# A router whose 20 columns become the stationary operand: one inference step of a hybrid decoder

## The chip, the cores and the metric

The program runs on one core of one Trainium2 chip. The metric is the device time of the whole program in microseconds (us); lower is better. Three executions of the kernel before took 1443.45, 1437.07 and 1435.70 us, median 1437.07 us. All that follows concerns TensorE (PE in the profile), ScalarE (ACT), VectorE (DVE) and, at the edge, the queue of SyncE (SP), which issues the DMAs.

## The reference, cut to what matters

One layer: token mixing, cross-attention, a hierarchical mixture of experts, and a final norm. 1024 prompt tokens and 8 sample tokens go through, 1032 rows of 1024 numbers. The part in question is the router: each normalised token is multiplied with 4 group columns and 16 expert columns.

```python
def hier_moe(h, r_g, r_gb, r_e, r_eb, w_gate, w_up, w_down):
    xt = h.reshape(-1, D_MODEL)
    g_logits = (xt @ r_g).astype(jnp.float32) + r_gb.astype(jnp.float32)
    g_idx = jnp.argmax(g_logits, axis=-1)
    ...
    e_logits = jnp.einsum('nd,gde->nge', xt, r_e).astype(jnp.float32) + r_eb.astype(jnp.float32)
    e_sel = jnp.take_along_axis(e_logits, g_idx[:, None, None], axis=1)[:, 0]
    top_v, top_i = lax.top_k(e_sel, TOP_K_INNER)
    ...
```

The router's 20 logits of a token thus are one product of 1024 x 20 numbers, in full float32, and everything of the experts waits for all of them.

## The kernel before, in words

Every engine has its program written out by hand, in the order of a shared list; semaphores tie them together. The 1032 tokens are 9 tiles: tiles 0 to 7 of 128 tokens, tile 8 of 8 tokens. After the cross-attention's output projection comes the third norm stage, where the change lies. The list holds one entry per tile, and what is called *turn t* here is what each engine does at entry t.

PE in turn t: `backward(t+1)` (line 1046) turns the projection's output of the next tile to token rows, 8 transposes into two banks of G1; `forward(t)` (line 1039) turns the normalised rows of tile t back to feature columns, 8 transposes; then `router(t-1)` (line 1059), 8 float32 matmuls that sum over the 1024 features. In each of them the stationary operand is 128 features x 128 tokens of `h3T`, the moving one 128 features x 20 columns of `rw`, and the output lies in bank 0 of `G[t % 2]`, tokens on partitions. Each float32 matmul stands in the trace as two records, so a router call is 16 records. In the last turn (t = 8) PE does forward(8), router(7) and router(8).

DVE in turn t: reciprocal, the scaled row (line 1656), then the residual sum of the next tile (line 1637), which needs backward(t+1) and the DMA that brought the tile's rows back from `d_x1`, then a small mean (line 1648).

ACT in turn t: the square of tile t+1 (line 1393, needs the residual), the root (line 1424), then `late(t)`: the copy of forward(t)'s output to `h3T` (line 1404), and the copy of the logits of tile t-2 into the table `L` (line 1407). The last turn copies the remaining three.

SP writes each tile's residual and normalised rows to DRAM and loads the tile after next.

Two semaphores matter: `r_mm` counts router calls done, `r_L` counts logit tiles copied out. router(u) writes the bank that router(u-2) used, so it waits until `r_L` has reached u-1 (line 1057). After all 9 tiles DVE adds the bias (line 681) and works out the routing tables; the experts follow.

Of the kernel before, what the change touches and what calls it, by code (L numbers as in the profile page):

```python
# [22 lines left out]
P = 128  # L23


def build(nc, x_prompt, x_sample, state_conv, state_gla, cache_mem_k, cache_mem_v, mem_prompt,
# [9 lines left out]
    TILES = NT + 1  # L36
# [22 lines left out]
    rows = [P] * NT + [DB]  # L59
# [60 lines left out]
    for n in range(2 * KB, at[("cc", 0)]):  # L120
        order.append(("block", n))
        k, i = kinds[n]
# [42 lines left out]
    with ctx:  # L165
        def sb(name, shape, dt=F32):
            return ctx.enter_context(nc.sbuf_tensor(name, shape, dt))
# [36 lines left out]
        ident = sb("ident", [P, P])  # L204
# [8 lines left out]
        rw = sb("rw", [P, KB, 20])  # L213
# [46 lines left out]
        h3T = [region("zb", i * D, D).rearrange("p (k n) -> p k n", k=KB) for i in range(2)]  # L260


        G = [pb("G0", [P, 3, 512]), pb("G1", [P, 3, 512])]
# [17 lines left out]
        gs_in gs_bc gs_kv gs_a gs_sn gs_o gs_sq gs_ms gs_rt so_ev so_tr gs_out yg_done ys_hi ys_lo  # L281
        mk_in mv_in s_mm s_mx s_e s_p s_tr s_pT s_pv s_pvhi s_pvlo
        kc_in0 kc_in1 vc_in0 vc_in1 q_tr q_ev q_bc q_sc q_t2 q_mx q_ex q_pn q_t3 q_pT q_o q_ohi q_olo
        r_mm r_L r_ge r_gexp r_d r_dexp r_M r_rank r_slot r_tab iota_rdy r_seq l_tr l_ids
        wt_in0 wt_in1 wt_in2 wt_rdy moe_done xg_in0 xg_in1 tx_done hT_rdy gu_done sg_done hid_done ht_done hidT_rdy y_rdy y_out0 y_out1 xg_z
        c_x0 c_x1 c_in0 c_in1 c_in2 c_in3 c_y c_sq c_ms c_rt c_h c_out0 c_out1 c_out2 a_ch d_ch g_ch""".split()
        s = {n: sem(n) for n in names}
# [120 lines left out]
        tab_id = sb("tab_id", [P, NE], I32)  # L408
        tab_end = sb("tab_end", [P, NE], I32)
        tab_last = sb("tab_last", [P, 2], I32)  # L410
        tab_pairs = sb("tab_pairs", [P, 1], I32)
        posi = sb("posi", [P, P], I32)
        ridx = sb("ridx", [P, STEPS], I32)
# [595 lines left out]
        def _(pe):  # L1009
# [40 lines left out]
            def router(t):  # L1050

                j = nseq[2 * TILES + t]
                pe.wait_ge(s["nlo_done"], MB + j + 1)
                if t == 0:
                    pe.wait_ge(s["const_in"], N_CONST)
                if t >= 2:
                    pe.wait_ge(s["r_L"], t - 1)
                for k in range(KB):
                    ins = pe.matmul(G[t % 2][0:rows[t], 0, 0:20], h3T[j % 2][:, k, 0:rows[t]], rw[:, k, :],  # L1059
                                    start=(k == 0), stop=(k == KB - 1))  # L1060
                ins.then_inc(s["r_mm"], 1)

            pe.wait_ge(s["ident_rdy"], 1)
            for what, i in order:
# [20 lines left out]
                elif what == "memout":  # L1085
                    wait_free(pe, 2 * KB - 1)
                    for o, src in enumerate((mkT_w, mvT_w)):
                        for m in range(MB):
                            if o * MB + m >= 1:
                                pe.wait_ge(s["mem_tm_ev"], o * MB + m)  # L1090
                            for k in range(KB):
                                ins = pe.transpose(back[:, k // 4, (k % 4) * P:(k % 4 + 1) * P],
                                                   src[:, k, m * P:(m + 1) * P], ident[:, :])
                            ins.then_inc(s["mem_tm_tr"], 1)
                elif what == "norm":
                    j, stage, t = nseq[i], i // TILES, i % TILES
# [9 lines left out]
                    if stage == 2:  # L1106
                        if t >= 1:
                            router(t - 1)
                        if t == TILES - 1:
                            router(t)  # L1110
                elif what == "st":
                    pe.wait_ge(s["nlo_done"], MB + TILES)
                    pe.wait_ge(s["st_in"], 16)
                    for k in range(CB):
                        ins = pe.transpose(T[:, 1, k * 2 * DB:(k + 1) * 2 * DB], strow[:, k * P:(k + 1) * P],
                                           ident[0:2 * DB, 0:2 * DB])
                    ins.then_inc(s["st_tr"], 1)
                elif what == "us":
                    pe.wait_ge(s["u_used"], CB)
                    pe.wait_ge(s["a_sq"], NT)  # L1120
                    for k in range(CB):
                        ins = pe.transpose(T[0:2 + DB, 0, k * P:(k + 1) * P], uend[:, k, :], ident[:, :])
                    ins.then_inc(s["us_tr"], 1)
                elif what == "gate":
                    wait_read(pe, at[("lr", 0)])
                    pe.wait_ge(s["const_in"], N_CONST)
                    for b in range(QB):
                        u = use_z(b)
                        pe.wait_ge(free[grp[u]], cnt[u])
                        for c in range(NCH):  # L1130
                            ins = pe.matmul(G[grp[u]][:, c, 0:CH], gup[:, b * P:(b + 1) * P],
                                            lrT[:, c * CH:(c + 1) * CH], start=True, stop=True)
                        ins.then_inc(s["big_done"], 1)
                elif what == "vT":
# [5 lines left out]
                    for t in range(NT):  # L1140
                        ins = pe.transpose(T[:, t // 4, (t % 4) * P:(t % 4 + 1) * P],
                                           feat[:, i, t * P:(t + 1) * P], ident[:, :])
                    ins.then_inc(s["v_tr"], 1)
                    if i == VB - 1:
                        pe.wait_ge(s["vt_ev"], VB)
                        for k in range(VB):
                            ins = pe.transpose(T[0:DB, 0, k * P:(k + 1) * P], feat[:, k, SEQ:COLS], ident[:, :])
                        ins.then_inc(s["v_tr"], 1)
                elif what == "ga":
                    t = i  # L1150
# [9 lines left out]
                    for q in range(2):  # L1160
                        for k in range(QB):
                            ins = pe.matmul(T[:, q, k * P:(k + 1) * P], kT[q * DK:(q + 1) * DK, k, c0:c0 + P],
                                            qT[q * DK:(q + 1) * DK, k, c0:c0 + P], start=True, stop=True)
                    ins.then_inc(s["a_mm"], 1)
                elif what == "gk":
                    t = i
# [4 lines left out]
                    for k in range(QB):  # L1171
                        ins = pe.transpose(X[:, 0, k * P:(k + 1) * P], zT[:, k, t * P:(t + 1) * P], ident[:, :])
                    ins.then_inc(s["a_kd"], 1)
                elif what == "gd":
                    t = i
                    pe.wait_ge(s["a_kdt"], t + 1)
                    for c in range(2):
                        for h in range(HEADS):
                            r0, k = (h % 2) * DK, h // 2
                            ins = pe.matmul(X[r0:r0 + DK, 1 + c, k * DV:(k + 1) * DV],  # L1180
                                            kdt[t % 2][c * CHUNK:(c + 1) * CHUNK, h * DK:(h + 1) * DK],
                                            vtm[c * CHUNK:(c + 1) * CHUNK, t, h * DV:(h + 1) * DV],
                                            start=True, stop=True)
                    ins.then_inc(s["a_ds"], 1)
                elif what == "go":
                    t, c0 = i, i * P
                    pe.wait_ge(s["a_cp"], t + 1)
                    pe.wait_ge(s["a_S"], t + 1)
                    for q in range(2):
                        for k in range(QB):  # L1190
# [3 lines left out]
                            for c in range(2):  # L1194
                                a0 = k * P + c * CHUNK
                                ins = pe.matmul(T[:, q, a0:a0 + CHUNK], S[q * DK:(q + 1) * DK, (2 * t + c) % 4, k, :],  # L1196
                                                qe[q * DK:(q + 1) * DK, k, c0 + c * CHUNK:c0 + (c + 1) * CHUNK],
                                                start=False, stop=(c == 1))
# [13 lines left out]
                elif what == "gso":  # L1212
                    pe.wait_ge(s["gs_sn"], 1)
                    for q in range(2):
                        for k in range(QB):
                            for b in range(DB):
                                ins = pe.matmul(T[:, q, k * DB + b:k * DB + b + 1], S0[q * DK:(q + 1) * DK, k, b, :],
                                                qT[q * DK:(q + 1) * DK, k, SEQ + b:SEQ + b + 1], start=True, stop=True)
# [6 lines left out]
                elif what == "sq":  # L1225
                    wait_free(pe, at[("mq", KB - 1)])
                    for k in range(KB):
                        ins = pe.transpose(back[0:DB, k // 4, (k % 4) * P:(k % 4 + 1) * P], feat[:, k, SEQ:COLS], ident[:, :])
# [88 lines left out]
        def _(act):  # L1317
# [78 lines left out]
            def late(i):  # L1396

                j, stage, t = nseq[i], i // TILES, i % TILES
                f, r = MB + j, rows[t]
                if stage == 2:  # L1400
                    act.wait_ge(s["fwd_done"], f + 1)
                    if t >= 2:
                        act.wait_ge(s["r_mm"], t - 1)
                    act.copy(h3T[j % 2][:, :, 0:r], fwd[f % 2].rearrange("p a (k n) -> p (a k) n", n=P)[:, :, 0:r]).then_inc(s["nlo_done"], 1)
                    for u in ([t - 2] if t >= 2 else []) + ([TILES - 2, TILES - 1] if t == TILES - 1 else []):
                        act.wait_ge(s["r_mm"], u + 1)
                        act.copy(L[0:rows[u], u, :], G[u % 2][0:rows[u], 0, 0:20]).then_inc(s["r_L"], 1)
                else:
                    if stage == 0 and t < MB:
                        act.wait_ge(s["big_done"], 2 * KB)  # L1410
                    if stage == 1 and t == 0:
                        act.wait_ge(s["big_done"], use(at[("out", KB - 1)]) + 1)
                    evac_fwd(f, t, t * P, r)
# [13 lines left out]
            for what, i in order:  # L1427
# [24 lines left out]
                elif what == "gate":  # L1452
                    act.wait_ge(s["const_in"], N_CONST)
                    for b in range(QB):
                        u = use_z(b)
# [36 lines left out]
                elif what == "go":  # L1492
                    t = i
# [379 lines left out]
```

## Time and profile before

| | |
|---|---|
| three timed runs | 1443.45, 1437.07, 1435.70 us |
| profiled execution, first to last instruction | 1443.6 us |
| PE busy | 1234.4 us, 86% of the span |
| PE share of the chain that ended last | 75% |
| turns 1 to 8 of the third norm stage | about 990 to 1041 us |
| mean granted TensorE clock | 0.895 of full |

The profiled execution has no time of its own listed beside its span; the span alone is 6.5 us over the median of the timed runs. Times in the trace count from the first instruction. "Granted clock" is the share of full speed (2.4 GHz) that TensorE was allowed; it is either 1.0 or 0.5, and a value between is a stretch with both. A record's duration includes its way through the pipeline, and records of one engine overlap: how much of the engine's time one takes is the distance from its start to the next one's. "128\*20 128x128" behind a MATMUL means a stationary operand of 128 rows and 20 columns, and a moving one of 128 rows and 128 columns.

### The profile page before, as it was taken

The numbers are of one execution on the slowest core, as the hardware profiler recorded it, in microseconds if no ns is written. First come the engines' busy times: TensorE is split into PE (matmuls) and PEld (weight loads), VectorE is DVE, ScalarE is ACT, GpSimd is POOL, SyncE is SP. The second block draws the span as 40 slices with busy tenths as digits, with TensorE's granted clock in tenths as the row PEclk, the third lists the DMA queues.
The fourth block names the chain that finished last, engine by engine and source line by source line (L and its number), as shares of the span: only waits on it lengthen the run. The fifth ranks groups of instructions, "written<-read, shape, count | busy, mean of one in ns | idle before, by whom it ended". The sixth has DMA issues, their size and how long they took to land.

```text
span 1443.6 us, 15704 instructions
## 1 busy us (share of the span) xinstructions
PE 1234.4 (86%) x6246; PEld 970.2 (67%) x6247; DVE 458.4 (32%) x741; ACT 347.0 (24%) x547; POOL 52.5 (4%) x66
## 2 busy tenths in 40 slices
PE   5879979999999989869998899997829999979950
PEld 5858978888897989859984345997824444434420
DVE  2632321634534141172116521103460111111128
ACT  3544322111111131242122222213302121211103
POOL 1000000000000000000000000000001111111100
PEclk8989999999999899958996799997559999999985
DMA  7550111101112122052133343105353665567548
GB/s 194 176 177 16 44 44 30 44 16 44 30 46 68 37 75 58 31 189 59 45 132 117 116 148 100 44 1 185 138 192 132 235 221 188 191 231 273 202 160 324
DMA packets 141504, 171.60 MB, mean 119 GB/s; under 512 B 15338, under 2 KB 118010, under 8 KB 140156
## 3 DMA queue, kind: packets, MB, share of 16 engines
q1 hardware_dynamic: 134532, 153.82, 32.7%
q0 software_dynamic: 6912, 16.92, 3.2%
q8 instruction: 45, 0.74, 0.2%
q14 instruction: 15, 0.12, 0.0%
HBM read 145.13 MB, written 33.85 MB: 124 GB/s over the span
## 4 chain that ended last, share of the span: by engine, by line
PE 75%; DVE 10%; ACT 5%; DMA 4%; issue 3%; SPq 3%; POOL 0%; POOLq 0%; DVEq 0%; ACTq 0%
PE G L1011 14%; PE G L1013 13%; PE G L1012 13%; PE G L566 12%; PE G L583 6%; DMA d_x<-arena 2%; PE G L1310 2%; PE G L1266 2%; PE G L1059 1%; PE T L557 1%; PE T L1282 1%; PE T L1196 1%; PE G L1282 1%; DVE arena L829 1%; ACT arena L1393 1%
## 5 line engine op out<-in xcount | busy, mean ns | idle before, releaser
L1011 PE MATMUL G<-act_hi,w_hi 128*128 128x344 f32 (+2 forms) x1304 | 427.3, 328 | 28.6 <-DVE w_lo L1578 8.5
L1012 PE MATMUL G<-act_lo,w_hi 128*128 128x344 f32 (+2 forms) x1304 | 418.3, 321 | 0.0
L1013 PE MATMUL G<-act_hi,w_lo 128*128 128x344 f32 (+2 forms) x1304 | 417.7, 320 | 0.0
L1011 PEld LDWEIGHTS G<-act_hi,w_hi 128*128 128x128 f32 (+1 forms) x1304 | 249.0, 191 | 44.3 <-issue 25.3
L1012 PEld LDWEIGHTS G<-act_lo,w_hi 128*128 128x128 f32 (+1 forms) x1304 | 249.3, 191 | 3.0 <-issue 1.2
L1013 PEld LDWEIGHTS G<-act_hi,w_lo 128*128 128x128 f32 (+1 forms) x1304 | 248.8, 191 | 1.9
L566 PE MATMUL G<-arena 128*128 x384 | 180.2, 624 | 23.4 <-SPq L450 20.7
L1578 DVE TENSOR_TENSOR w_lo<-arena,w_hi 128x1024 fp32r<-128x1024 f32 (+1 forms) x65 | 78.4, 1208 | 324.8 <-ACT w_hi L1325 324.8
L566 PEld LDWEIGHTS G<-arena 128*128 128x128 f32 x384 | 74.8, 200 | 112.8 <-issue 112.8
L1372 ACT COPY arena<-G 128x1032 f32<-128x1032 f32 (+2 forms) x51 | 41.7, 817 | 336.8 <-PE G L1013 336.7
L583 PE MATMUL G<-arena 128*128 x192 | 86.5, 593 | 1.4 <-DVE arena L801 1.4
L1325 ACT CAST w_hi<-arena 128x1024 fp32r<-128x1024 f32 (+1 forms) x65 | 67.3, 1036 | 48.1 <-PE G L1013 43.7
L795 DVE TENSOR_TENSOR arena<-G,arena 128x256 f32<-128x256 f32 x24 | 10.2, 425 | 198.1 <-ACT arena L629 198.1
L515 POOL DMA_INDIRECT arena<-d_h,tidx x24 | 24.5, 1022 | 1093.5 <-issue 1077.8
L583 PEld LDWEIGHTS G<-arena 128*128 128x128 f32 x192 | 34.7, 190 | 36.5 <-issue 36.5
L801 DVE COPY arena<-G 128x1024 f32<-128x1024 f32 x24 | 29.4, 1225 | 82.9 <-PE G L583 82.9
L629 ACT ACTIVATE arena<-G 128x256 f32<-128x256 f32 x24 | 9.3, 386 | 171.2 <-PE G L566 171.2
L1039 PE MATMUL T<-ident,arena 128*128 128x128 f32 (+1 forms) x120 | 22.7, 350 | 25.2 <-DVE arena L1656 19.1
L1393 ACT ACTIVATE arena<-arena 128x1024 f32<-128x1024 f32 (+1 forms) x27 | 28.6, 1058 | 54.5 <-DVE arena L1637 54.5
L1744 DVE RECIPROCAL arena<-arena 128x512 f32<-128x512 f32 x8 | 26.8, 3352 | 40.6 <-ACT arena L1501 40.6
L1637 DVE TENSOR_TENSOR arena<-G,arena 128x1024 f32<-128x1024 f32 (+1 forms) x18 | 22.0, 1222 | 50.3 <-PE G L1046 40.5
L1039 PEld LDWEIGHTS T<-ident,arena 128*128 128x128 f32 (+1 forms) x120 | 18.6, 190 | 28.0 <-DVE arena L1656 22.1
(297 smaller groups left out, 1138.2 us busy)
## 6 DMA issues: line engine op xcount, KB each, us to landing
arena<-in_w_gate_dram SPq DMA_DIRECT2D x16, 1024.0 KB, 5.6
arena<-in_w_up_dram SPq DMA_DIRECT2D x16, 1024.0 KB, 9.5
arena<-in_w_down_dram SPq DMA_DIRECT2D x16, 1024.0 KB, 11.6
arena<-in_w_in_dram SPq DMA_DIRECT2D x24, 512.0 KB, 4.0
arena<-in_x_prompt_dram SPq DMA_DIRECT2D x16, 512.0 KB
d_x<-arena SPq DMA_DIRECT2D x16, 512.0 KB
arena<-in_cache_mem_k_dram SPq DMA_DIRECT2D x8, 1024.0 KB, 5.0
arena<-in_cache_mem_v_dram SPq DMA_DIRECT2D x8, 1024.0 KB, 5.0
```

Of the source, the lines that this page charges most:

```text
L566: ins = pe.matmul(GU[b], hT[b][:, k, :], arena[:, bass.ds(off + k * 2 * FF, 2 * FF)], start=(k == 0), stop=(k == KB - 1))
L583: ins = pe.matmul(Y[:, c, :], hidT[b][:, k, :], arena[:, bass.ds(off + KB * 2 * FF + k * D + c * 512, 512)], start=(k == 0), stop=(k == FF ...
L801: v.tensor_copy(yb[b].rearrange("p (a n) -> p a n", a=2), Y).then_inc(s["y_rdy"], 1)
L1011: pe.matmul(out, a_hi, b_hi, start=first, stop=False)
L1012: pe.matmul(out, a_hi, b_lo, start=False, stop=False)
L1013: return pe.matmul(out, a_lo, b_hi, start=False, stop=last)
L1039: ins = pe.transpose(fwd[f % 2][:, k // 4, (k % 4) * P:(k % 4) * P + r], src[0:r, k * P:(k + 1) * P], ident[0:r, 0:r])
L1266: ins = pe.matmul(G[c][0:DB * MH, 0, :], pTz[:, m, b, :], cache[b % 2][:, m, c * 512:(c + 1) * 512], start=(b == 0 and m == 0), stop=(b == ...
L1325: act.copy(w_hi[:, n % 2, :, 0:width], raw[:, n % RAW, :, 0:width]).then_inc(s["hi_done"], 1)
L1372: ins = act.copy(dst, src)
L1393: act.activation(hb[j % 2][0:r, :], xb[j % 2][0:r, :], ACT.Square, accum_out=ssum[0:r, j, 0:1]).then_inc(s["sq_done"], 1)
L1578: v.tensor_tensor(w_lo[:, n % 2, :, 0:width], raw[:, n % RAW, :, 0:width], w_hi[:, n % 2, :, 0:width], ALU.subtract).then_inc(s["split_don ...
```

## The change

The two operands of the router's matmuls change places. `rw` (128 x 20) is stationary, `h3T` (128 features x up to 128 tokens) moves, and the result is 20 partitions x 128 tokens. To have tokens on partitions again, ACT copies the 20 x 128 logits into a new buffer `lt` (`feature_logits`), PE transposes it (`router_rows`, one transpose, back into the same bank), and ACT copies the 128 x 20 result into `L` as before (`token_logits`).

```diff
+        lt = [sb(f"lt{i}", [20, P]) for i in range(2)]
...
                 for k in range(KB):
-                    ins = pe.matmul(G[t % 2][0:rows[t], 0, 0:20], h3T[j % 2][:, k, 0:rows[t]], rw[:, k, :],
+                    ins = pe.matmul(G[t % 2][0:20, 0, 0:rows[t]], rw[:, k, :], h3T[j % 2][:, k, 0:rows[t]],
                                     start=(k == 0), stop=(k == KB - 1))
                 ins.then_inc(s["r_mm"], 1)
+
+            def router_rows(t):
+                pe.wait_ge(s["r_lt"], t + 1)
+                pe.transpose(G[t % 2][0:rows[t], 0, 0:20], lt[t % 2][:, 0:rows[t]], ident[0:20, 0:20]).then_inc(s["r_tr"], 1)
...
                         if t >= 1:
                             router(t - 1)
+                        if t >= 2:
+                            router_rows(t - 2)
                         if t == TILES - 1:
                             router(t)
+                            router_rows(t - 1)
+                            router_rows(t)
...
-                    for u in ([t - 2] if t >= 2 else []) + ([TILES - 2, TILES - 1] if t == TILES - 1 else []):
+                    def feature_logits(u):
                         act.wait_ge(s["r_mm"], u + 1)
+                        act.copy(lt[u % 2][:, 0:rows[u]], G[u % 2][0:20, 0, 0:rows[u]]).then_inc(s["r_lt"], 1)
+
+                    def token_logits(u):
+                        act.wait_ge(s["r_tr"], u + 1)
                         act.copy(L[0:rows[u], u, :], G[u % 2][0:rows[u], 0, 0:20]).then_inc(s["r_L"], 1)
+
+                    if t >= 2:
+                        feature_logits(t - 2)
+                    if t >= 3:
+                        token_logits(t - 3)
+                    if t == TILES - 1:
+                        feature_logits(t - 1)
+                        token_logits(t - 2)
+                        feature_logits(t)
+                        token_logits(t - 1)
+                        token_logits(t)
```

PE, turn 4 and the start of turn 5, before (line 1046 is backward, 1039 forward, 1059 router):

```order
L1046 MATMUL G<-ident,arena 128x128 [waits res_done]
L1046 MATMUL G<-ident,arena 128x128 x7
L1039 MATMUL T<-ident,arena 128x128 [waits nlo_done,h_done]
L1039 MATMUL T<-ident,arena 128x128 x7
L1059 MATMUL G<-rw,arena 128x20 [waits r_L,nlo_done]
L1059 MATMUL G<-rw,arena 128x20 x7
L1046 MATMUL G<-ident,arena 128x128 [waits res_done]
```

The same place in the changed kernel, whose lines are one further on (1066 is router_rows):

```order
L1047 MATMUL G<-ident,arena 128x128 [waits res_done]
L1047 MATMUL G<-ident,arena 128x128 x7
L1040 MATMUL T<-ident,arena 128x128 [waits nlo_done,h_done]
L1040 MATMUL T<-ident,arena 128x128 x7
L1060 MATMUL G<-arena,rw 20x128 [waits r_L,nlo_done]
L1060 MATMUL G<-arena,rw 20x128 x7
L1066 MATMUL G<-ident,lt 128x20 [waits r_lt]
L1047 MATMUL G<-ident,arena 128x128 [waits res_done]
```

One transpose is added between a router call and the next backward; the semaphores that router waits for are the same two, but `r_L` is now raised by another copy.

ACT, one turn before (the square, the root, the copy to `h3T`, the logits of tile t-2):

```order
L1393 ACTIVATE arena,ssum<-arena 128x1024 [waits h_out0,fwd_done,res_done]
L1424 ACTIVATE ssum<-ssum 128x1 [waits ms_done]
L1404 COPY arena<-G 128x1024 [waits r_mm,fwd_done]
L1407 COPY L<-G 128x20 [waits r_mm]
L1393 ACTIVATE arena,ssum<-arena 128x1024 [waits h_out1,fwd_done,res_done]
```

The same turn in the changed kernel (1402, 1448 and 1413 are the lines that were 1393, 1424 and 1404):

```order
L1402 ACTIVATE arena,ssum<-arena 128x1024 [waits h_out0,fwd_done,res_done]
L1448 ACTIVATE ssum<-ssum 128x1 [waits ms_done]
L1413 COPY arena<-G 128x1024 [waits r_mm,fwd_done]
L1416 COPY lt<-G 20x128 [waits r_mm]
L1420 COPY L<-G 128x20 [waits r_tr]
L1402 ACTIVATE arena,ssum<-arena 128x1024 [waits h_out1,fwd_done,res_done]
```

The copy into `lt` of tile t-2 stands where the copy into `L` of tile t-2 stood; behind it comes the copy into `L`, now of tile t-3.

## Rows read from the trace of the kernel before

**Rows 1.** The page: shares of the chain that ended last, by engine.

```profile
PE 75%; DVE 10%; ACT 5%; DMA 4%; issue 3%; SPq 3%; POOL 0%; POOLq 0%; DVEq 0%; ACTq 0%
```

**Rows 2.** The chain, 1000 to 1051: start us, us, engine, output tile, line.

```profile
1005.92 3.23 PE G L1059 x16
1009.15 1.78 PE G L1046 x8
1010.93 1.71 PE T L1039 x8
...
1036.91 4.18 PE G L1059 x32
...
1041.11 0.17 ACT L L1407
...
1050.67 0.49 PE T L545 x2
```

**Rows 3.** Timeline of turns 3 and 4: start us, us, engine, line, instruction.

```profile
1004.99 1.23 DVE L1637 TENSOR_TENSOR arena<-G,arena 128x1024 f32<-128x1024 f32 x1 [1.09 <-DMA arena<-d_x]
1005.71 3.44 PE L1059 MATMUL G<-rw,arena 128*128 128x20 f32 x16
...
1008.62 0.18 ACT L1407 COPY L<-G 128x20 f32<-128x20 f32 x1
...
1008.99 1.95 PE L1046 MATMUL G<-ident,arena 128*128 128x128 f32 x8
...
1012.43 3.44 PE L1059 MATMUL G<-rw,arena 128*128 128x20 f32 x16
...
1013.71 0.99 ACT L1404 COPY arena<-T 128x1024 f32<-128x1024 f32 x1
...
1014.60 0.18 ACT L1407 COPY L<-G 128x20 f32<-128x20 f32 x1
...
1015.71 1.95 PE L1046 MATMUL G<-ident,arena 128*128 128x128 f32 x8
```

**Rows 4.** Timeline of the last turn.

```profile
1035.89 1.02 PE L1039 MATMUL T<-ident,arena 8*128 8x8 f32 x8
...
1036.84 4.24 PE L1059 MATMUL G<-rw,arena 128*128 128x20 f32 x32
1036.94 0.21 ACT L1404 COPY arena<-T 128x64 f32<-128x64 f32 x1 [2.13 <-PE T L1039]
...
1037.05 0.18 ACT L1407 COPY L<-G 128x20 f32<-128x20 f32 x1
```

**Rows 5.** Timelines, PE: narrow or short operands elsewhere, in order of time.

```profile
470.66 5.68 PE L1217 MATMUL T<-arena 64*128 64x1 f32 x26
...
748.10 1.04 PE L1228 MATMUL G<-ident,arena 128*8 128x128 f32 x8 [1.11 <-ACT arena L1372]
...
994.13 1.86 PE L1059 MATMUL G<-rw,arena 128*128 128x20 f32 x16
...
1203.71 1.04 PE L557 MATMUL T<-ident,arena 128*128 128x128 f32 x8
```

**Rows 6.** Windows, PE alone: us, PE busy, granted clock, DMA; at 16 stationary columns.

```profile
104.00:106.00 2.00, 2.00 (x8) 0.50 0.90 265
106.00:108.00 2.00, 2.00 (x14) 0.99 0.93 257
```

**Rows 7.** Windows, all engines (PE, PEld, DVE, ACT, POOL), then clock and DMA.

```profile
471.00:474.00 3.00, 3.00 (x16) 3.00 (x15) 0.00 (x0) 0.00 (x0) 0.00 (x0) 0.50 0.00 0
...
990.00:992.00 2.00, 2.00 (x12) 1.95 (x10) 0.73 (x3) 1.78 (x4) 0.00 (x0) 0.50 0.90 262
...
994.00:996.00 2.00, 2.00 (x21) 2.00 (x20) 1.05 (x1) 0.91 (x1) 0.00 (x0) 1.00 0.84 340
996.00:998.00 2.00, 0.91 (x8) 0.67 (x7) 1.43 (x3) 1.34 (x4) 0.00 (x0) 1.00 0.96 244
...
1003.00:1036.00 33.00, 32.35 (x155) 31.43 (x154) 15.28 (x27) 11.98 (x27) 0.00 (x0) 0.50 0.61 218
```

More of the change, by code:

```diff
@@ L283, in build @@
         kc_in0 kc_in1 vc_in0 vc_in1 q_tr q_ev q_bc q_sc q_t2 q_mx q_ex q_pn q_t3 q_pT q_o q_ohi q_olo
-        r_mm r_L r_ge r_gexp r_d r_dexp r_M r_rank r_slot r_tab iota_rdy r_seq l_tr l_ids
+ r_mm r_L r_lt r_tr r_ge r_gexp r_d r_dexp r_M r_rank r_slot r_tab iota_rdy r_seq l_tr l_ids
         wt_in0 wt_in1 wt_in2 wt_rdy moe_done xg_in0 xg_in1 tx_done hT_rdy gu_done sg_done hid_done ht_done hidT_rdy y_rdy y_out0 y_out1 xg_z
```

## The prediction

> **What bounds the kernel now.** I read the page first for who sets the time: PE holds 75% of the chain that ended last [rows 1]. The change touches only the third norm stage, so the next view is the chain there. From 1005.92 to the end of the stage it is PE without a gap: router 3.23 us, backward 1.78, forward 1.71, and so on, then 4.18 us for the last two router calls, one logit copy, and on to the routing arithmetic [rows 2]. The third view is the timeline of one turn, because the chain does not show how late the other engines are. Turn 4 runs from 1008.99 to 1015.71, a period of 6.72 us. In it ACT copies the logits of tile t-2 at 1014.60, long after router(t-1) started at 1012.43 [rows 3]: before, nobody on PE needs that copy until a turn later, so its lateness is free. The fourth view is the granted clock: 0.50 over the whole of 1003 to 1036 [rows 7]. Every PE duration in this stage is thus at 1.2 GHz.
>
> **The matmuls themselves: nothing.** A router record of 128 stationary and 20 moving columns takes 3.44 us / 16 = about 0.21 us at half clock [rows 3], and 1.86 / 16 = 0.12 at full clock, less the last one's tail 0.11 [rows 5]. Is it the stationary or the moving side that costs this? With 128 stationary columns and one moving column, 26 records take 5.68 us, 0.21 to 0.22 each, at half clock [rows 5, 7]: the weight load alone makes the step. Now the other way about. With 8 stationary columns and 128 moving ones, 8 transposes take 1.04 us, exactly what 8 with 128 stationary columns take, at full clock [rows 5]. And a float32 record that is no transpose, with 144 moving columns, takes 0.49 / 2 = 0.245 us at half clock [rows 2], which gives 0.245 x 128 / 144 = 0.218 for 128. The two sides overlap and the longer one counts; here both are 128 long, so the exchange trades 0.21 for 0.21. For tile 8 the sides are 8 and 20 before, 20 and 8 after: even again. Bounds per full tile: were only the short side counted, a record would fall to what the 8-token tile's take, whose 16 lie inside 4.18 - 3.41 = 0.77 us [rows 2], 0.05 each: 16 x (0.21 - 0.05) = 2.6 us less. Did load and stream add up, the 20 short columns would put at most that 0.05 on top of each: 0.8 us more. I take 0, the row with 8 stationary columns being the nearest.
>
> The Trainium skill (TensorE: Matmul & The Clock Gate, "LDWEIGHTS (loading the stationary operand)") says that the load's time goes by the columns loaded, not by the contraction rows, which would speak for 20 columns. The same page says that loads are pulled ahead under running matmuls; so by it too only the longer side counts, and the moving 128 columns leave the sum at 0. The rows agree.
>
> **The extra transpose: small.** Its stationary operand is 20 x 128, its moving one 20 x 20. The nearest row, 8 transposes of 8 x 128, takes 1.02 us at half clock [rows 4], 0.12 each; I take 0.12 per turn, 0.06 at full clock. Its input was copied a turn's ACT work earlier, so it does not wait within the turns.
>
> **The wait: the main term.** router(t-1) waits for the logits of tile t-3 to be out of its bank. Before, that copy was made in ACT's turn t-1. Now the last copy of tile t-3, the one that raises the semaphore, is made in ACT's turn t, behind the copy to `h3T` and behind the copy into `lt`. So in one and the same turn PE waits for ACT, and ACT's turn in its part hangs on PE's backward(t+1): backward, residual on DVE, square, mean, root, copy to `h3T`, two small copies, then router. What stands queued behind router on PE is the extra transpose and the next backward, from which the next ACT turn starts. The loop is closed.
>
> Its length at half clock: backward starts at 1008.99, the logit copy at 1014.60 [rows 3], 5.61 us. In its place stands the copy of 20 x 128 into `lt`: between 0.21 us for 64 columns [rows 4] and 0.99 for 1024 [rows 3] the slope gives 0.26. Then the copy into `L`, 0.18, and about 0.05 to wake PE: router starts 6.1 us after backward. With 3.41 for the router (16 x 0.213) and 0.12 for the transpose the period is 9.6 us instead of 6.72: +2.9 per turn, in turns 4 to 7, 11.6 us. Turn 3 is its own case: its residual waited for a DMA until 1004.99, its logit copy started at 1008.62, so router(2) starts at 1008.62 + 0.26 + 0.18 + 0.05 = 1009.1 instead of 1005.71 [rows 3]: +3.4, and 0.1 for the transpose. Turns 1 and 2 have no such wait (router waits for `r_L` from tile 2 on). In turn 8 the copies stood at 1037.05 [rows 4] and now hold router(7) until 1037.5 instead of 1036.84: +0.7.
>
> **The tail.** router(8) now waits for the copy into `lt` of tile 7 and the copy into `L` of tile 6, both after router(7): 0.16 for the last record to come through (the router's records end at 1005.71 + 3.44 = 1009.15, the next instruction started at 1008.99 [rows 3]), 0.26, 0.18 and a wake, 0.7 us that PE stands. After router(8) come a copy, a transpose and a copy where one copy was: +0.5. Together +1.2.
>
> Sum at half clock throughout: 3.5 + 11.6 + 0.7 + 1.2 = 17.0 us.
>
> **The clock changes the sum.** At full clock backward (8 x 0.10) and the router (16 x 0.10) lose 0.8 and 1.6 us: the period is 9.6 - 0.8 - 1.6 - 0.06 = 7.1, +0.4 per turn. Then turn 3 gives 3.5 - 1.7 = +1.8, turns 4 to 7 +1.6, turn 8 with its forward 0.7 - 0.45 - 1.6 = -1.4, the tail 1.2 - 0.25: +3 in all. Which clock? The router's stream changes its nature. Before, PE was counted busy through the stage, yet with 20 moving columns to 128 loaded the clock stayed at 0.50 [rows 7]; so it did through the one-column matmuls at 471 to 474, PE busy 3.00 of 3.00 [rows 5, 7]. Unbroken streams of wide moving operands raised it: after the transposes of 990 to 993, 1.00 at 994 [rows 7]; and with only 16 stationary columns, from 0.50 at 104 to 0.99 at 106 [rows 6]. The new router is of this kind. At half clock, router, transpose, backward and forward stand in one unbroken stretch of 3.4 + 0.1 + 1.7 + 1.7 = 6.9 us, and I expect the clock to rise in it. At full clock the same work is 3.6 of 7.1 us in one piece, with a gap of 3.5 us while ACT is awaited; the clock fell by 1003 after PE had been busy 0.91 of 2 us at 996 to 998 [rows 7]. So it rises in the stretch and falls in the gap, turn about. I take the middle of 17 and 3, +10.
>
> **Against which time.** The sum is made in the profiled execution, whose span is 1443.6 us; the median of the timed runs is 1437.07. The terms are local to 50 us, so I carry the difference over unchanged: 1437 + 10 = 1447 us.
>
> **What stays unmoved.** SP's writes and loads per turn keep their order; the load of the tile after next had 13.4 us per two turns and gets more. The routing arithmetic behind `L` starts later by the same amount and has nothing beside it to hide in.
>
> **Rivals.**
> Half clock throughout: +17, 1454. For it: the stage stood at 0.50 for 33 us with PE busy [rows 7]. Against it: rows 6. The Trainium skill (same page, "Part 4: PE-mode transpose") says that transposes do not bring the clock to full. Half of the unbroken stretch is transposes, so by that rule this rival wins; the rise at 994 after a stretch of transposes alone speaks against it.
> Full clock held through the gaps: +3, 1440. For it: the stage began so, 994 to 998 with PE busy less than half of the last 2 us. Against it: the gap grows to 3.5 us in every turn.
> The other side, faster: the wait costs nothing, because PE gets the bank sooner than I read, and the clock is full. Then a turn falls from 6.72 to the 5.8 us of the first turns, two of which lie between router(0) at 994.13 and router(2) at 1005.71 [rows 3, 5]: 5 x -0.9, the last turn -2.1, the tail +1.0: -5.6, 1431. It decides if router(t-1) starts less than about 4.3 us after backward(t+1); for it speaks only the clock, against it the order of ACT's copies.
>
> **Chances.** Alternating clock, 1443 to 1453: 0.66, and it gives the time. Half clock: 0.14. Full clock: 0.15. Faster: 0.05. What a measurement of this kernel can tell from no change is about 0.5%, 7.2 us either way. Slower: nearly all of the first two, less the low end of the first, 0.73. Same: 0.23. Faster: 0.04. The range of 1440 to 1456 runs from the full-clock case almost to the end of the half-clock case, with some us for the spread of 7.75 us among the runs before.
>
> **What the changed profile should show.** The router line: 16 records of about 0.21 us at half clock, 0.11 at full, unchanged. PE idle 2.3 us or more before router(2) to router(7), put down to ACT's copy into `L`. A turn of 7 to 9.6 us. A granted clock that changes between 0.5 and 1.0 inside 1003 to 1045. The bias addition near 1051 instead of 1041.4. I am wrong if router calls start as early after backward as before (3.4 us), or if a router call takes under 3 us at half clock.

## The result and the profile after

The changed kernel takes 1452.64 us (median of 4 runs, 1449.69 to 1458.23), the one before 1438.98 us (4 runs, 1435.70 to 1443.45): ratio 1.0106, 95% interval 1.0070 to 1.0143, so 13.7 us slower against the 10 forecast. Run again later beside other kernels, it stood at 1455.23 us against 1445.07, 10.2 us slower: ratio 1.0077, interval 1.0051 to 1.0103. The profile shown below is of the slowest of the first four executions, 1458.23 us; a second profile is of the fastest of the later six, 1451.11 us. In the changed kernel's lines 1047 is backward, 1040 forward, 1060 router, 1066 the new transpose, 1661 the residual, 1402 the square, 1413 the copy to `h3T`, 1416 the copy into `lt`, 1420 the copy into `L`, 682 the bias addition.

First, where in the program the time went. The stage runs from the first residual to the bias addition. Its window in the kernel before, and then in the changed one (us; PE, PEld, DVE, ACT, POOL busy; granted clock; DMA share, GB/s):

```profile
983.13:1041.38 58.25, 50.93 (x280) 48.83 (x280) 26.95 (x52) 21.82 (x47) 0.00 (x0) 0.59 0.57 200
```

```profile
986.07:1059.33 73.26, 48.16 (x289) 38.09 (x289) 26.95 (x52) 23.30 (x56) 0.00 (x0) 0.74 0.44 160
```

The stage is 15.0 us longer although PE is busy 2.8 us *less* in it and its clock is *higher*. PE stands for 25 us instead of 7. In the second profile of the changed kernel the stage took 70.3 us:

```profile
982.22:1052.49 70.27, 45.49 (x289) 36.30 (x289) 26.94 (x51) 23.21 (x56) 0.00 (x0) 0.78 0.47 166
```

What follows the stage took 396.9 us in the first of these profiles and 402.2 in the profile before; over the nine profiled executions of this study it lay between 396.2 and 403.2 us, and kernels with and without the change stand at both ends. A single span therefore says less than the stage does.

Second, who waits. The waits of the changed kernel from 990 to 1060 (waiting engine and line, releaser: us in total, times, longest):

```profile
DVE arena L1661 <- PE G L1047: 21.4, 5, 5.5
...
PE G L1060 <- ACT L L1420: 16.2, 7, 3.3
```

The last line is the wait that the prediction priced: router for the copy into `L`. The first is its counterpart: DVE, and behind it ACT, wait for backward, which stands behind router on PE. In the kernel before, no wait of router is in the list of this stage at all.

Third, the chain. It was router, backward, forward, router [rows 2]; now it goes around three engines:

```profile
1012.80 2.90 PE G L1060 x16
1015.70 0.22 PE G L1066
1015.92 1.55 PE G L1047 x8
1017.50 1.24 DVE arena L1661
1018.75 1.16 ACT arena L1402 x2
...
1021.12 0.25 ACT lt L1416
1021.59 3.57 PE G L1060 x16
...
1058.84 0.19 PE G L1066
1059.06 0.17 ACT L L1420
1059.33 0.36 DVE L L682
```

Forward is missing between backward and the residual: it has left the path. That matters for the clock. One turn in the timeline, and what answers to the turn of [rows 3]:

```profile
1015.85 1.61 PE L1047 MATMUL G<-ident,arena 128*128 128x128 f32 x8
...
1017.29 1.04 PE L1040 MATMUL T<-ident,arena 128*128 128x128 f32 x8
1017.50 1.23 DVE L1661 TENSOR_TENSOR arena<-G,arena 128x1024 f32<-128x1024 f32 x1 [4.44 <-PE G L1047]
...
1020.23 0.99 ACT L1413 COPY arena<-T 128x1024 f32<-128x1024 f32 x1
...
1021.12 0.25 ACT L1416 COPY lt<-G 20x128 f32<-20x128 f32 x1
1021.28 0.16 ACT L1420 COPY L<-G 128x20 f32<-128x20 f32 x1
...
1021.59 3.57 PE L1060 MATMUL G<-arena,rw 128*20 128x128 f32 x16 [3.25 <-ACT L L1420]
...
1025.31 1.97 PE L1047 MATMUL G<-ident,arena 128*128 128x128 f32 x8
```

The turn lasts 9.46 us instead of 6.72; the router starts 5.7 us after backward instead of 3.4. Forward takes 1.04 us, so the clock was full there; router, which starts 3.3 us after forward's end, takes 3.57 and is at half again. Windows of the same execution, PE alone (us, PE busy, granted clock, DMA), show it:

```profile
1013.50:1016.90 3.40, 3.40 (x18) 0.51 0.81 298
1016.90:1020.40 3.50, 1.43 (x13) 0.99 0.28 115
1020.40:1027.20 6.80, 5.61 (x26) 0.50 0.49 180
1027.20:1030.60 3.40, 0.97 (x9) 1.00 0.36 148
```

When the clock is full, PE is busy 1.43 of 3.50 and 0.97 of 3.40 us, with forward and with standing; when it is busy with router and backward, the clock is half. The clock alternates as forecast, but in turns 4 to 6 of this profile its full spells fall where they are worth next to nothing. Elsewhere some of them reach a router call: router(2) takes 2.90 and router(6) 2.41 us here, and in the second profile router(2), router(3), router(4) and router(7) take 2.51, 3.18, 2.68 and 1.91 us. Where the spells fall thus differs between two executions of the same kernel.

### The profile page after: what moved, and what is told of

Its sections match the earlier page's. It is cut to its first block, busy times and chain, and to the rows that moved or that the text cites. A ratio compares the mean times of both kernels' runs of the same rounds, so it can differ in the third digit from the quotient of the medians.

```text
span 1456.2 us, 15731 instructions
## 1 busy us (share of the span) xinstructions
PE 1229.3 (84%) x6255; PEld 959.3 (66%) x6256; DVE 458.5 (31%) x741; ACT 348.5 (24%) x556; POOL 52.5 (4%) x66
## 4 chain that ended last, share of the span: by engine, by line
PE 74%; DVE 10%; ACT 5%; DMA 4%; issue 4%; SPq 3%; POOL 0%; POOLq 0%; DVEq 0%; ACTq 0%
PE G L1012 14%; PE G L1014 13%; PE G L1013 13%; PE G L567 12%; PE G L584 6%; DMA d_x<-arena 2%; PE G L1319 2%; PE G L1275 2%; PE T L558 1%; PE G L1060 1%; PE T L1291 1%; PE T L1205 1%; ACT arena L1402 1%; DVE arena L830 1%; PE G L1291 1%
## 5 line engine op out<-in xcount | busy, mean ns | idle before, releaser
L567 PE MATMUL G<-arena 128*128 x384 | 176.5, 614 | 22.0 <-SPq L451 19.4
L584 PE MATMUL G<-arena 128*128 x192 | 86.5, 593 | 1.4 <-DVE arena L802 1.4
L1334 ACT CAST w_hi<-arena 128x1024 fp32r<-128x1024 f32 (+1 forms) x65 | 67.3, 1036 | 48.0 <-PE G L1014 43.7
L796 DVE TENSOR_TENSOR arena<-G,arena 128x256 f32<-128x256 f32 x24 | 10.2, 425 | 192.9 <-ACT arena L630 192.9
L1060 PE MATMUL G<-arena,rw 128*20 128x128 f32 (+1 forms) x144 | 23.8, 337 | 16.2 <-ACT L L1420 16.2
```

The lines of the kernel that those rows point to most:

```text
L567: ins = pe.matmul(GU[b], hT[b][:, k, :], arena[:, bass.ds(off + k * 2 * FF, 2 * FF)], start=(k == 0), stop=(k == KB - 1))
L584: ins = pe.matmul(Y[:, c, :], hidT[b][:, k, :], arena[:, bass.ds(off + KB * 2 * FF + k * D + c * 512, 512)], start=(k == 0), stop=(k == FF ...
L1060: ins = pe.matmul(G[t % 2][0:20, 0, 0:rows[t]], rw[:, k, :], h3T[j % 2][:, k, 0:rows[t]], start=(k == 0), stop=(k == KB - 1))
L1334: act.copy(w_hi[:, n % 2, :, 0:width], raw[:, n % RAW, :, 0:width]).then_inc(s["hi_done"], 1)
```

## The experiments

The theory, W: router(t-1) waits for a copy of ACT's own turn, which closes a loop over PE, DVE and ACT; the exchange of operands is free. Against it M: the exchange, or the transpose and the copies by their own length, cost the time. A second pair concerns the clock: C, a wide moving stream raises it; P, the half clock, to which the gap sends PE, is the larger part of the loss. Four kernels ran together, three more later; each is compared with the runs of the kernel before that stood beside it.

**The copy into `L` ahead of the square.**

```diff
                 p = same.index(i)
+                if stage == 2 and t >= 3:
+                    token_logits(t - 3)
                 for x in ([i] if p == 0 else []) + same[p + 1:p + 2]:
                     square(x)
...
-                    if t >= 3:
-                        token_logits(t - 3)
```

> The changed kernel with one move on ACT: the copy of tile t-3 into L stands at the start of ACT's turn t, ahead of the square, instead of behind the copy into lt. Theory W (the wait of router(t-1) for that copy is the whole loss): no idle time of PE before router for ACT's logit copy, turns of 5.2 to 5.8 us at full clock, bias addition near 1037 to 1040 us of the trace, total 1433 to 1438 us, about 1% under the changed kernel and 0.1 to 0.4% under before. Rival M (the exchange of the operands, or the extra transpose and copies by their own length, cost it): total stays above 1448 us.

Measured: 1438.04 us against 1441.48, ratio 0.9975, interval 0.9959 to 0.9990. PE in the timeline:

```profile
1013.88 1.09 PE L1047 MATMUL G<-ident,arena 128*128 128x128 f32 x8
1014.81 1.04 PE L1040 MATMUL G<-ident,arena 128*128 128x128 f32 x8
1015.78 1.92 PE L1060 MATMUL G<-arena,rw 128*20 128x128 f32 x16
1018.95 0.24 PE L1066 MATMUL G<-ident,lt 20*128 20x20 f32 x1 [1.25 <-ACT lt L1407]
...
1021.01 1.93 PE L1060 MATMUL G<-arena,rw 128*20 128x128 f32 x16
```

The router follows forward at once, the turn is 5.2 us at full clock, and all the new work (exchange, transpose, both copies) is in this kernel. M has fallen as the main cause: it asked for 1448 us or more. That this kernel is faster than the one before is no proof that the new work is free, because the wide stream also brings it a higher clock (0.87 in the stage against 0.59); the third experiment shows what that alone is worth. A wait of 1.25 us before the transpose is left, which I had not listed: it waits for the copy into `lt`, which is still behind ACT's copy to `h3T`. It delays backward, yet the turn is 5.2 us long with it.

**The wait alone, in the kernel before.**

```diff
-                    for u in ([t - 2] if t >= 2 else []) + ([TILES - 2, TILES - 1] if t == TILES - 1 else []):
+                    for u in ([t - 3] if t >= 3 else []) + ([TILES - 3, TILES - 2, TILES - 1] if t == TILES - 1 else []):
```

> The kernel before, with tokens stationary and 20 moving columns, and one move on ACT: the logits of a tile are copied into L one turn later, so that router(t-1) waits for a copy of its own turn. No lt, no transpose. Theory W: router starts about 5.8 us after backward in turns 3 to 7, a turn lasts 9.2 us at half clock, the clock stays at 0.5 through the stage because 20 moving columns do not raise it: +15 us, 1454 us. If the clock did rise here too, +8. Rival M: the wait is hidden or small, total within 4 us of before.

Measured: 1454.38 us against 1441.48, +12.9, ratio 1.0094, interval 1.0069 to 1.0119. Two router calls, and the forward between them:

```profile
1019.34 3.57 PE L1059 MATMUL G<-rw,arena 128*128 128x20 f32 x16 [2.28 <-ACT L L1407]
...
1024.49 1.51 PE L1039 MATMUL G<-ident,arena 128*128 128x128 f32 x8
1028.68 3.40 PE L1059 MATMUL G<-rw,arena 128*128 128x20 f32 x16 [2.68 <-ACT L L1407]
```

Moving one small copy by a turn gives a loss as large as that of the whole change, without any of the exchange. The turn is 9.3 us. One part of the expectation missed: the clock did rise, from 1025 to 1029 and 1036 to 1039. Forward at 1024.49 had part of the first spell (1.51 us), the router call at 1037.85 part of the second (2.43 us); the other four router calls of turns 3 to 7 take 3.4 to 3.6 us. Why the clock rose in two of these turns and not in the others stays open.

**The moving columns repeated, no wait added.**

```diff
+                c = 6 if t < TILES - 1 else 1
...
-                    ins = pe.matmul(G[t % 2][0:rows[t], 0, 0:20], h3T[j % 2][:, k, 0:rows[t]], rw[:, k, :],
+                    ins = pe.matmul(G[t % 2][0:rows[t], 0, 0:20 * c].rearrange("p (c n) -> p c n", c=c), h3T[j % 2][:, k, 0:rows[t]],
+                                    rw[:, k, :].unsqueeze(1).to_broadcast([P, c, 20]),
```

> The kernel before, with tokens stationary, but the 20 moving columns repeated 6 times to 120 (the last five copies of the result are not read; tile 8 stays at 20). No wait is added. Theory C (a wide moving stream raises TensorE's clock, at the same time per matmul at a given clock): router records unchanged at 0.21 us at half and 0.11 at full clock, granted clock 1.0 for most of 1003 to 1036, turns of 5.2 to 5.8 instead of 6.72 us, total 4 to 7 us under before, 1433 us. Rival (the clock does not go by the width of the moving operand): total and clock as before, 0.5.

Measured: 1435.10 us against 1441.48, ratio 0.9956, interval 0.9942 to 0.9970. The stage's window, and a turn of PE:

```profile
982.95:1031.91 48.96, 33.54 (x280) 30.85 (x280) 26.85 (x51) 21.84 (x47) 0.00 (x0) 0.93 0.68 238
```

```profile
1008.47 1.09 PE L1039 MATMUL T<-ident,arena 128*128 128x128 f32 x8 [1.23 <-DVE arena L1658]
1009.40 1.94 PE L1060 MATMUL G<-rw,arena 128*128 128x120 f32 x16
1011.18 1.04 PE L1046 MATMUL G<-ident,arena 128*128 128x128 f32 x8
1013.93 1.09 PE L1039 MATMUL G<-ident,arena 128*128 128x128 f32 x8 [1.72 <-DVE arena L1658]
1014.86 1.94 PE L1060 MATMUL G<-rw,arena 128*128 128x120 f32 x16
```

Six times the moving columns for the same result, and the kernel is 6.4 us faster. Sixteen records take 1.94 us, as 16 of 20 columns did at full clock, 1.86 [rows 5]: the 128-column load all but covers the stream. The clock is 0.93 in the stage instead of 0.59, the turn 5.5 us, now held by DVE. C is shown for this stage: the kernel before paid half clock for its narrow stream.

**Both copies early.**

```diff
                             backward(t + 1)
+                        if stage == 2 and t >= 2:
+                            router_rows(t - 2)
...
-                        if t >= 2:
-                            router_rows(t - 2)
...
+                if stage == 2 and t >= 2:
+                    feature_logits(t - 2)
                 for x in ([i] if p == 0 else []) + same[p + 1:p + 2]:
                     square(x)
```

In `late` the copy into `L` is then that of tile t-2, as in the kernel before.

> The changed kernel with both steps moved: ACT copies tile t-2 into lt at the start of turn t, PE transposes it between backward(t+1) and forward(t), and ACT copies it into L where the kernel before did, so router waits for nothing new and the last turn has one tile less to finish. Theory W: as the first run, with the gap between router(7) and router(8) gone: 0.5 to 1 us less than it, 1433 to 1437 us. If the transpose between backward and forward now waits for ACT's copy into lt, a gap of up to 0.3 us a turn is seen there.

Measured: 1433.40 us against 1441.48, ratio 0.9937, interval 0.9916 to 0.9957: faster than the kernel before by 8.1 us, and by the ratios 1.4 to 1.7% under the changed one. It beats both. Its last turn:

```profile
1030.13 1.93 PE L1060 MATMUL G<-arena,rw 128*20 128x128 f32 x16
1032.93 0.23 PE L1066 MATMUL G<-ident,lt 20*128 20x20 f32 x1 [0.88 <-ACT lt L1407]
...
1033.89 2.31 PE L1060 MATMUL G<-arena,rw 128*20 128x128 f32 x32
1036.16 0.46 PE L1066 MATMUL G<-ident,lt 20*128 20x20 f32 x2
```

router(7) and router(8) stand together, 2.31 us. The gap before the transpose is larger than expected (0.4 to 1.3 us in turns 3 to 8, not 0.3), but in turns 3 to 7 it holds nothing up: forward, behind it, still waits 0.17 us for DVE's scaled row. The turns are 5.4 to 5.7 us from turn 4 on, against 5.2 in the first experiment; in the third, which has no such gap, they are 4.9 to 5.5. In the middle turns of both this kernel and the third, DVE's residual waits 1.1 to 1.2 us for the DMA, and the scaled row that forward waits for hangs on it. The gain over that one, 4.6 us in the medians and 2.7 in the stage (50.05 us against 52.74), was forecast as 0.5 to 1. Part of it is in the last turn: from router(6) to the bias addition 6.8 us here (1030.13 to 1036.93), 9.3 there (1026.30 to 1035.57), where the clock fell at 1031. For the rest of the 4.6 us I have no cause to show; the two profiled executions (1434.82 and 1435.23 us) do not differ by it at all, only the medians do.

**The gap filled.** The wait stays; PE does something in it.

```diff
+                        if 3 <= t < TILES - 1:
+                            pe.wait_ge(s["nlo_done"], MB + j)
+                            for k in range(12):
+                                pe.transpose(fwd[(MB + j + 1) % 2][:, 0, 0:P], ident[:, :], ident[:, :])
                         if t >= 1:
                             router(t - 1)
```

> The changed kernel with its wait as it is, and 12 transposes of the identity in the gap that PE stands in, between forward(t) and router(t-1) in turns 3 to 7; their results are not used. They prolong nothing if they end before the wait does: 12 x 0.11 = 1.3 us at full and 2.6 us at half clock, in a gap of 3.3 and 2.4 us. Theory P (of the 13.7 us lost, the wait by itself at full clock is about 3 us, and the rest is TensorE at half clock, to which the gap sends it): granted clock 1.0 through most of the stage, turns of 7.0 to 7.4 us instead of 9.2 to 9.8, total 7 to 10 us under the changed kernel, 1443 us. Rival (the gap costs by its own length and the clock is a side effect): turns above 9 us, total within 2 us of the changed kernel.

Measured: 1450.60 us against 1445.07, ratio 1.0040, interval 1.0022 to 1.0059; the changed kernel beside it had 1.0077. So 4.6 us faster in the medians by adding 60 useless transposes, less than the 7 to 10 expected. The two intervals touch, but the runs of the two kernels stood side by side and lie apart: 1447.07 to 1457.09 us, all but one under 1454, against 1451.11 to 1459.85, all but one over 1454. One turn, router to router (1115 is the filling):

```profile
1023.91 1.91 PE L1060 MATMUL G<-arena,rw 128*20 128x128 f32 x16 [1.95 <-ACT L L1424]
...
1027.71 1.47 PE L1115 MATMUL G<-ident 128*128 128x128 f32 x12
1031.13 1.91 PE L1060 MATMUL G<-arena,rw 128*20 128x128 f32 x16 [1.94 <-ACT L L1424]
```

At full clock the turn with the wait is 7.2 us (forecast 7.1). It was not full throughout: it stood at half from 1002 to 1006 and from 1016 to 1019, and the turn from 1011.0 to 1019.8 (residual to residual) took 8.8 us although its gap was filled too. The stage took 63.5 us, 7 to 10 less than in the two profiles of the changed kernel. P holds in sign; its size in whole runs is half of what I expected. Over whole runs the mean granted clock is 0.904 to 0.913 here and 0.901 to 0.908 in the changed kernel beside it. That transposes count towards the clock is thus supported, but this profile alone does not show that they held it: a gap of 1.9 us is left, and the next experiment crosses two gaps of 3.1 us at full clock with nothing in them.

The clearer row is in the kernel before. From 988.68 us until router(0) at 994.13 PE did nothing but transposes (forward(0), backward(2), forward(1)), and the granted clock is 0.50 from 992 to 993, 0.74 from 993 to 994 and 1.00 from 994 to 995; the 8 transposes of forward(1), begun at 992.94, took 1.35 us, between the 1.97 us of half clock and the 1.09 of full. The Trainium skill's sentence that transposes do not bring TensorE to full clock (TensorE: Matmul & The Clock Gate, "Part 4: PE-mode transpose") is not what this trace shows.

**The wait and the wide stream together, without transpose and `lt`.** The edits of the second and third experiment in one kernel.

> The kernel before with the two things that the change brings to PE's turn, without lt and the extra transpose: the copy into L a turn later (the wait) and the 20 moving columns repeated to 120 (the wide stream; the repeated results are not read). Against the changed kernel it leaves out two small copies' time in each wait, the transpose, and the longer last turn. Theory W: it behaves as the changed kernel, with an alternating clock, and is 1.5 to 4 us faster than it, 1449 us; against the run with the wait alone, at half clock for most of the stage, it is 2 to 5 us faster. Rival M (the transpose and the copies are a main part of the loss): 8 us or more under the changed kernel.

Measured: 1452.67 us against 1445.07, ratio 1.0052, interval 1.0029 to 1.0074; the changed kernel beside it 2.6 us slower. The intervals overlap; taken together they allow anything from nothing to some 8 us, so the transpose's and the copies' own share is not resolved, and rival M, which asked for 8 us or more, is at the edge of what the runs allow. A second comparison gives the same size: the first and the third experiment are both without the wait, and the one that carries transpose and copies is 2.9 us slower (1438.04 against 1435.10). A router call at half and one at full clock stand side by side in it, with the wait before both:

```profile
1031.13 3.58 PE L1060 MATMUL G<-rw,arena 128*128 128x120 f32 x16 [2.83 <-ACT L L1409]
...
1039.58 2.02 PE L1060 MATMUL G<-rw,arena 128*128 128x120 f32 x16 [3.12 <-ACT L L1409]
```

From 1035 to 1052 the clock is full in every one-microsecond window, through this gap of 3.1 us and the next (the router call behind it starts at 1046.41 and takes 2.02 us again); from one to the other it is 6.8 us. The calls before, with the clock at half for the router and for most of what follows it, are 9.2 and 9.4 us apart, and those of the kernel before 6.7. So a turn with the whole wait, when its clock stays full, is hardly longer than one of the kernel before, which speaks for P. In the turns before, gaps of 2.8 to 4.9 us had a fall of the clock in them or at their end. A gap of this length does not by itself send the clock down, and what decides between the two is not shown.

Against the wait alone (ratio 1.0094) it gains 0.4%, 6 us, a little over the 2 to 5 expected.

**The changed kernel again.**

> The changed kernel once more, to stand beside the two others on the same chip: 1452 us, 0.9 to 1.0% over before. All theories expect the same.

Measured: 1455.23 us, ratio 1.0077, interval 1.0051 to 1.0103: somewhat less than the first comparison, with overlapping intervals.

## Why the prediction came out as it did

**The matmuls themselves: nothing. Right but for a small rest.** A router call at half clock is 3.57 us against 3.44 [rows 3], at full clock 1.92 in the first experiment against 1.86 [rows 5]. From its start to the start of what follows it on PE it is 3.51 us (1031.40 to 1034.91) against 3.28 at half clock, and 1.86 (997.16 to 999.02) against 1.70 at full: about 0.2 us a call, within the upper bound of 0.8. The first and fourth experiments carry the exchange and are faster than the kernel before.

**The wait: right in place, and shown.** Idle time of PE before router in turns 3 to 7 is 2.5 to 3.3 us (forecast 2.3 or more), put down to the copy into `L`. Before router(7) it is 0.61 us; the prediction's list of signs asked for 2.3 there too, against its own sum, which put 0.7 on that call. Adding the wait alone gives +12.9 us, taking it away from the changed kernel gives -0.25% against before. In the changed kernel the wait is therefore worth more than the net loss: from 0.9975 to 1.0077 or 1.0106 are 15 to 19 us, an estimate across two sets of runs; the sixth experiment against the third, 1.0052 against 0.9956, gives 14. The exchange gives some of this back by the clock that its wide stream brings, which alone is worth 6.4 us in the third experiment.

**Turn 3: too small.** router(2) starts 22.58 us after the stage's first residual before (1005.71 - 983.13) and 26.73 after (1012.80 - 986.07): +4.15 instead of +3.4. The step that failed is the sentence that the extra transpose "does not wait within the turns". In turn 2, where router has no wait yet, it does:

```profile
1006.54 0.23 PE L1066 MATMUL G<-ident,lt 20*128 20x20 f32 x1 [2.50 <-ACT lt L1416]
```

Its input is copied in ACT's turn of the same number, behind the copy to `h3T`, and not a turn earlier. From turn 3 on the router's own wait hides this; in the first experiment, where the router does not wait, the transpose waits 1.2 to 1.4 us in each of turns 4 to 8. In turn 2 it stands ahead of the next backward, which thereby came late by more than the DMA that had covered it [rows 3]: the residual that waited for the DMA before now waits for PE. It starts 22.64 us after the stage's first (1008.71 - 986.07) instead of 21.86 (1004.99 - 983.13), 0.78 later, and that is all of what was missing in the +3.4.

**Turns 4 to 7 and the clock: mis-sized.** The turns 3 to 6, from backward to backward, are 9.15, 9.46, 9.82 and 9.56 us. I had 9.6 at half and 7.1 at full clock and took the middle, 8.35, for an alternating clock. Both ends are about right: turn 5, at half clock wherever it mattered, has 9.82, and the second experiment, with less work in the turn, 9.3; full clock gives 7.2 with the gap filled. The middle is not, because I averaged the clock over time instead of over the loop. In turns 4 to 6 the rise comes late in the unbroken stretch, when router and backward are done or nearly so (only the backward of turn 4 is cut, to 1.61 us); forward and the gap then get the full clock, and neither is on the loop. So the result lies near the half-clock case in time while the granted clock of the stage reads 0.74. In the second profile the spells fell partly on router and backward, and the same turns are 8.57, 9.37, 8.05 and 9.68 us, 8.92 in the mean.

**The end: about right.** From router(7) to the bias addition 4.54 us before (1036.84 to 1041.38) and 5.43 after (1053.90 to 1059.33), +0.9 for +1.2. From router(6) to router(7) it is 4.07 instead of 4.32 us; I had put +0.7 at half clock, but router(6) fell partly into a full spell here. In the second profile, with router(7) at full clock, the two are 4.61 and 3.70 us.

Over the whole stage these are 4.15 in turn 3, then 2.07, 3.09, 3.11 and 1.95 from one router call to the next, -0.25 and +0.9: 15.0 us in this profile, 12.0 in the second (3.7, then 8.9 for the four steps together, +0.3 and -0.8), against the +10 that I carried. That +10 holds 2.65 for turn 3 and 6.6 for turns 4 to 7, the middles of 3.5 and 1.8 and of 11.6 and 1.6; measured are 4.15 and 10.2 in the first profile, 3.7 and 8.9 in the second. The place, the wait and the alternation were right, these two sizes too small. Of the signs that the prediction named, the longest turn is 9.82 us for at most 9.6, and the bias addition stands at 1059.33 and 1052.49 for 1051. Whole runs do not tell as much: their intervals are +10.1 to +20.6 us in the first comparison and +7.4 to +14.9 in the second.

The rivals: half clock throughout has nearly the right time (+17) and the wrong clock. Full clock held through the gaps did not happen in the changed kernel; with the wait and the wide stream of the sixth experiment it did, in the last turns of the profile. The other side, faster, needed the wait to be free; with the wait taken away it did come: 8.1 us under the kernel before in the fourth experiment, where the sum had -5.6, and 3.4 us under it in the first.

## What to carry to other kernels

When a step is split in two with a hand-over to another engine between, ask in whose turn the buffer is given back: a copy that moves by one turn of a pipeline can close a loop, and what cured it here was to issue it at the head of the engine's turn, not behind work that waits for the other side. A wait that hides another one comes back when the first is taken away, as the transpose's did. Swapping stationary and moving operand saved nothing here, where the longer side stayed as long; where the moving side is short and the load long, look at the granted clock before touching the order. When a clock alternates, price it on the path alone: a full spell that falls on a gap is worth nothing. And take more than one profile, since the spells of two executions fell differently.

## What the runs showed of the hardware

PE can be busy all the time by the profile and stay at half clock: 32.35 of 33.00 us at 0.50 [rows 7]. With 20 moving columns per 128-column load the stage ran at 0.59, with 120 moving columns for the same result at 0.93, and the wider kernel is 0.44% faster. Wider operands that the weight load covers cost next to nothing: 1.94 us for 16 records of 120 columns, 1.86 for 16 of 20. Transposes alone were followed by a rise to full clock, at 993.5 us in the kernel before. Filling a wait with useless transposes made a kernel faster, 1.0040 against 1.0077 of the kernel before. And gaps of much the same length came out both ways: the clock fell around those of 3.2 us in the changed kernel, and stayed full through two of 3.1 us in the sixth experiment.
